# Routing block 0 before blocks 1 and 2 are projected, with its U dots beside their heads

### What is the reference?

```python
h = x @ w_in                                     # q, k, v of 8 differential and 8 stick-breaking heads
mixed = concat(diff_attention(...), stick_breaking_attention(...))
x = layer_norm(ALPHA * x + mixed @ w_out)        # ln1
# PEER: product-key routing to 16384 experts, 8 heads, 16 experts a head
q = x @ peer_w_q
s1, i1 = top_k(scores of q against 128 keys of half 0, 16); s2, i2 = the same for half 1
top, pos = top_k(s1[:, None] + s2[None, :], 16); eidx = index of the expert of each
g = softmax(top)
act = gelu(einsum('nd,nhkd->nhk', x, peer_u[eidx])) * g
x = layer_norm(ALPHA * x + einsum('nhk,nhkd->nd', act, peer_v[eidx]))   # ln2
```

### Which lines change?

The eight heads are gone through twice. First for block 0 alone: the tokens are TensorE's stationary operand and the weights of q and k move in matmuls of 512 columns; the rows are turned by transposes for the scores. Then block 0's output projection, ln1, queries and the first two of its four choices of experts. Then the heads again for blocks 1 and 2, with the weights in a ring of four chunks. So all of `w_in` is loaded, rounded and split twice (another 50 MB). Beside each head of the second pass, six U dots of block 0 run, from three row buffers; 84 of the dots lie ahead of ln1 of blocks 1 and 2, and 140 instead of 128 ahead of the hot stretch. Choices 2 and 3 of block 0 follow heads 1 and 3 of the second pass. The loops over heads on the chip become unrolled code. The last stretch, in which U dots and V rows alternate, starts at dot 180 instead of 176.

```diff
+FIRST_SLOTS = (4, 0, 1)
+DOTS_A_HEAD = 6
+DOTS_BESIDE_HEADS = H * DOTS_A_HEAD
+DOTS_TO_RESIDUALS = 84
+DOTS_WITH_CHOICE = 4
+CHOICES_AT = {1: 2, 3: 3}
+DOTS_BEFORE_HOT = H * K + 3 * DOTS_WITH_CHOICE
+DOTS_BETWEEN_BLOCKS = 6
+def dots_at_token(b, n):
+    return DOTS_BEFORE_HOT + b * (P // HOT_PER_DOT + DOTS_BETWEEN_BLOCKS) + n // HOT_PER_DOT + 1
...
-            with sp.Fori(1, H - 1) as h:
+            for j in range(4):
+                load_rows(1, j)
+            for half in range(2):
+                load_v(1, half)
+            for half in range(2):
+                load_x(1, half)
+            for h in range(1, H):
                 load_past(h, (0, 1))
-                load_qk(h + 1)
+                if h + 1 < H:
+                    for j in range(4):
+                        load_rows(h + 1, j)
+                    for half in range(2):
+                        load_v(h + 1, half)
                 load_past(h, (2, 3))
...
-                pool.wait_ge(u_dotted, u_ahead(i) + 1 + EARLY_SLOTS)
+                slot, before = u_slot(i), u_before(i)
+                if before is not None:
+                    pool.wait_ge(u_dotted, before + 1)
+                elif slot in FIRST_SLOTS:
+                    pool.wait_ge(query_done[0], 16)
+                    pool.wait_ge(rows_stored, 32 * H)
+                else:
+                    pool.wait_ge(w_used, 2 * ALL_UNITS)
...
+            def project_rows(h, between={}):
...
+                    n = h * UNITS + u
+                    pe.wait_ge(w_low_ready, n + 1)
+                    if h == 0 and u % 2 == 0:
+                        pe.wait_ge(x_low_ready, u // 2 + 1)
+                    if u == 0 and h > 0:
+                        pe.wait_ge(rows_copied, h)
+                    out = rows_ps.rearrange("p (s n) -> p s n", s=4)
+                    for t in (2 * u, 2 * u + 1):
+                        high = w_high[n % HIGH_UNITS[0]].rearrange("p (s t n) -> p s t n", s=4, t=2)[:, :, t % 2, :]
+                        pe.matmul(out, x_high[0][:, t, :], high, start=(t == 0), stop=False)
+                        pe.matmul(out, x_low[0][:, t, :], high, start=False, stop=False)
+                        mm = pe.matmul(out, x_high[0][:, t, :], w_qk_low[:, :, t, :], start=False, stop=(t == DT - 1))
+                    mm.then_inc(w_used, 1)
+                    if u in between:
+                        between[u]()
...
+            def project_qk1(h, s):
...
+                for u in (2 * s, 2 * s + 1):
+                    n = h * UNITS + u
+                    pe.wait_ge(w_low_ready, ALL_UNITS + n + 1)
+                    if h == 0 and s == 0 and u == 0:
+                        pe.wait_ge(x_low_ready, 2 * X_PARTS)
+                    out = item_bank(s)[:, 0:T1]
+                    for t in range(8):
+                        at = slice(t * P, (t + 1) * P)
+                        high = w_high[n % HIGH_UNITS[1]][:, at]
+                        low = w_ring_low[n // 2 % W_RING][:, u % 2 * UNIT + t * P:u % 2 * UNIT + (t + 1) * P]
+                        d = u % 2 * 8 + t
+                        pe.matmul(out, high, x_high[1][:, d, :], start=(d == 0), stop=False)
+                        pe.matmul(out, high, x_low[1][:, d, :], start=False, stop=False)
...
-            for s in range(4):
-                project_qk(0, s)
-            for b in range(NB):
-                project_v(0, b)
+            project_rows(0)
+            project_v0(0)
             pe.wait_ge(pool_init, POOL_CONSTS)
-            with pe.Fori(0, H - 1) as h:
-                own_scores(h)
-                project_qk(h + 1, 0, {2 * j: partial(stream_scores, h, j) for j in range(STREAMS)})
-                project_qk(h + 1, 1, {1: partial(past_scores, h)})
-                project_qk(h + 1, 2)
-                project_qk(h + 1, 3)
-                turn(h)
-                project_v(h + 1, 0)
-                values(h, 0)
-                project_v(h + 1, 1)
-                values(h, 1)
-                project_v(h + 1, 2)
-            def project_out(grp, g, slot, banks, between={}):
+            turn_rows(0)
+            for h in range(H - 1):
+                own_scores0(h)
+                for j in range(STREAMS):
+                    stream_scores(h, j)
+                project_rows(h + 1, {1: partial(past_scores, h)})
+                project_v0(h + 1)
+                turn_rows(h + 1)
+                turn(0, h)
+                for kind in range(2):
+                    values0(h, kind)
...
+            for s in range(2, 4):
+                project_qk1(0, s)
+            for u in range(4):
+                project_v1(0, u)
+            for h in range(H - 1):
+                own_scores1(h)
+                for s in range(4):
+                    project_qk1(h + 1, s)
+                turn(1, h)
+                for kind in range(2):
+                    if kind == 0:
+                        project_v1(h + 1, 0)
+                        project_v1(h + 1, 1)
+                    values1(h, kind)
+                project_v1(h + 1, 2)
+                project_v1(h + 1, 3)
...
-            choose(0, 0)
...
-            dots_and_choice(0, 0, 1)
-            dots_of(1, 0, 2)
-            add_residual(1, 0, out_banks(0), 4)
-            dots_of(1, 2, 4)
-            add_residual(1, 1, out_banks(1), 2 * 4)
-            dots_of(1, 4, 9)
-            add_residual(1, 2, out_banks(2), 3 * 4)
-            dots_of(1, 9, 13)
-            add_residual(1, 3, out_banks(3), 4 * 4)
+            normalise(0)
+            for u in range(4):
+                low_chunk(0, u)
...
+            dve.wait_ge(rows_stored, 32 * H)
+            choose(0, 0)
+            choose(0, 1)
+            for u in range(8, UNITS):
+                low_chunk(0, u)
+            for u in range(4):
+                low_chunk(1, u)
+            def attend1(h):
+                ahead = h + 1 < H
+                more = h * DOTS_A_HEAD
+                read_scores(1, h)
+                if ahead:
+                    low_chunk(h + 1, 4)
+                    low_chunk(h + 1, 5)
+                dots_upto(more + 1)
+                weigh_probs(1, h)
+                if ahead:
+                    low_chunk(h + 1, 6)
+                    low_chunk(h + 1, 7)
+                add_suffixes(1, h)
+                dots_upto(more + 3)
+                if ahead:
+                    low_chunk(h + 1, 8)
+                    low_chunk(h + 1, 9)
+                dots_upto(more + 4)
+                if ahead:
+                    low_chunk(h + 1, 10)
+                    low_chunk(h + 1, 11)
+                dots_upto(more + 5)
+                for p in range(PLACES):
+                    if (h - 1) * DOTS_A_HEAD < (p + 1) * K <= h * DOTS_A_HEAD:
+                        weigh(p)
+                dots_upto(more + 6)
+                if h + 2 < H:
+                    for u in range(4):
+                        low_chunk(h + 2, u)
+            for h in range(H):
+                attend1(h)
+                if h in CHOICES_AT:
+                    choose(0, CHOICES_AT[h])
+            assert done[0] == DOTS_BESIDE_HEADS
+            normalise(1)
+            dve.wait_ge(rows_loaded[1], 16)
+            for n, upto in enumerate((56, 64, 72, 78)):
+                add_residual(1, n, out_banks(n), OUT_ORDER_1.index((n, 3)) + 1)
+                dots_upto(upto)
             ln1_moments(1)
-            dots_of(1, 13, 14)
+            dots_upto(81)
             ln1_shift(1)
...
-            dots_and_choice(2, 0, 2)
-            dots_of(3)
-            dots_and_choice(4, 0, 3)
-            for j in range(3):
-                dots_and_choice(5 + j, 1, j)
-            choose(1, 3)
+            dots_upto(PLACES * K // 2)
+            choose(1, 0)
             weigh(H - 1)
-            i = H * K
+            for j in range(1, 4):
+                dots_and_choice(H * K + j * DOTS_WITH_CHOICE, 1, j)
+            assert done[0] == DOTS_BEFORE_HOT
+            i = DOTS_BEFORE_HOT
```

More of the change, by code:

```diff
@@ L36 @@
 T = NB * P
+T1 = 2 * P
 H = 8
@@ L111, with count @@
 GROUPS = ((0,), (1, 2))
+def count(grp, h, per, n=0):
+    return per[0] * h + n if grp == 0 else per[0] * H + per[1] * h + n
+ONCE = (1, 1)
+PER_BLOCK = (1, 2)
+SCORES_READ = (2, 4)
+SUFFIXES = (1, 2)
+PROBS = (2, 4)
+QK_COPIES = (3, 5)
+V_COPIES = (1, 2)
+WT_COPIES = (1, 2)
+O_COPIES = (2, 2)
 OUT_ORDER = ((0, 0), (1, 0), (2, 0), (0, 1), (1, 1), (2, 1), (0, 2), (0, 3), (1, 2), (1, 3), (2, 2), (2, 3),
              (3, 0), (3, 1), (3, 2), (3, 3))
+OUT_ORDER_1 = ((0, 0), (0, 1), (1, 0), (1, 1), (2, 0), (2, 1), (0, 2), (0, 3), (1, 2), (1, 3), (2, 2), (2, 3),
+               (3, 0), (3, 1), (3, 2), (3, 3))
 LANES = 4
@@ L188, in build @@
[L188 to L196, removed]
+        LATER = 5504
@@ new lines, in build @@
+        qk1 = cut(5 * T1).rearrange("p (s n) -> p s n", s=5)
+        v_new1 = cut(2 * 256).rearrange("p (b n) -> p b n", b=2)
+        attention1 = taken[0]
```

(230 more changed lines are left out.)

897 lines of the change are left out of this document (499 added, 398 removed).

### What did one profiled run look like?

How to read it: one execution, slowest core, us unless ns; L and a number is a source line. 1 busy time by engine, 2 the same in 40 slices (tenths; PEclk the granted TensorE clock), 3 DMA queues, 4 the chain that set the end, 5 groups by cost and what they waited for, 6 DMA issues and landing times.

```text
span 2547.1 us, 29215 instructions
## 1 busy us (share of the span) xinstructions
PE 2322.3 (91%) x11802; PEld 1684.3 (66%) x11802; DVE 1466.0 (58%) x2342; ACT 379.7 (15%) x657; POOL 662.5 (26%) x470
## 2 busy tenths in 40 slices
PE   8999999988988958777799799999999999999992
PEld 8999999956734847777799698644444444444441
DVE  3333333343676778678669396255555555555658
ACT  3333333331101101000023131000000000000001
POOL 2000000000131545222103213143333434434321
PEclk9999999998998979999999899999999999999996
DMA  6433343365996999999999999999999999999994
GB/s 256 144 138 140 140 144 144 144 242 212 382 418 270 401 387 405 421 422 421 419 356 366 418 396 389 381 418 414 417 419 410 419 408 412 418 412 421 388 410 205
DMA packets 129924, 861.41 MB, mean 338 GB/s; under 512 B 14752, under 2 KB 14880, under 8 KB 33824
## 3 DMA queue, kind: packets, MB, share of 16 engines
q1 hardware_dynamic: 63360, 425.88, 42.1%
q0 software_dynamic: 56960, 408.97, 39.2%
q10 hardware_dynamic: 9504, 25.17, 2.5%
HBM read 833.75 MB, written 26.21 MB: 338 GB/s over the span
## 4 chain that ended last, share of the span: by engine, by line
DMA 45%; PE 40%; DVE 9%; issue 3%; POOL 2%; ACT 1%; DVEq 0%; ACTq 0%; SPq 0%; POOLq 0%
DMA scratch<-peer_v,idx_v 26%; PE bank L1271 10%; DMA cache<-u_tiles 10%; DVE scratch L1676 5%; PE bank L1113 4%; PE bank L991 4%; PE bank L992 3%; PE bank L995 3%; DMA arena<-peer_u,idx_u 3%; PE bank L1254 3%; DMA scratch<-peer_u,idx_u 3%; DMA ln_rows<-u_tiles 3%; PE bank L1140 2%; PE bank L1013 2%; PE bank L1009 2%
## 5 line engine op out<-in xcount | busy, mean ns | idle before, releaser
L1615 DVE CUSTOM_DVE_ANT_0 arena<-arena,x 128x2048 f32<-128x2048 f32 x220 | 501.0, 2285 | 140.7 <-DMA arena<-peer_u,idx_u 140.7
L1676 DVE SCALAR_TENSOR_TENSOR scratch<-scratch,gate 128x2048 f32<-128x2048 f32 x112 | 263.3, 2351 | 373.7 <-DMA scratch<-peer_v,idx_v 373.3
L596 POOL DMA_INDIRECT arena<-peer_u,idx_u x220 | 312.1, 1419 | 549.3 <-DVE dots L1615 507.5
L611 POOL DMA_INDIRECT scratch<-peer_v,idx_v x112 | 228.6, 2041 | 466.2 <-DVE scratch L1676 443.9
L1271 PE MATMUL bank<-scratch,cache 128*128 128x128 f32 x2048 | 246.1, 280 | 60.7 <-DMA cache<-u_tiles 60.7
L1271 PEld LDWEIGHTS bank<-scratch,cache 128*128 128x128 f32 x2048 | 237.5, 195 | 67.6 <-DMA cache<-u_tiles 67.6
L1271 PE MATMUL bank<-scratch,ln_rows 128*128 128x128 f32 x2048 | 241.2, 277 | 37.1 <-DMA ln_rows<-u_tiles 35.2
L1327 DVE TENSOR_TENSOR arena_rounded<-arena,w_high 128x1024 fp32r<-128x1024 f32 x96 | 113.8, 1222 | 266.5 <-ACT w_high L678 266.4
L1271 PEld LDWEIGHTS bank<-scratch,ln_rows 128*128 128x128 f32 x2048 | 233.0, 192 | 43.3 <-DMA ln_rows<-u_tiles 41.4
L1294 PE MATMUL bank<-ln_rows,scratch 128*128 128x512 f32 x512 | 230.1, 592 | 0.7 <-ACT scratch L856 0.7
L1294 PE MATMUL bank<-cache,scratch 128*128 128x512 f32 x512 | 230.0, 592 | 0.0
(11 more groups left out here) (212 smaller groups left out, 2991.5 us busy)
## 6 DMA issues: line engine op xcount, KB each, us to landing
ln_rows<-u_tiles SPq DMA_DIRECT2D x64, 1024.0 KB, 14.8
cache<-u_tiles SPq DMA_DIRECT2D x64, 1024.0 KB, 14.4
ln_rows<-peer_v SPq DMA_DIRECT2D x64, 1024.0 KB, 9.6
cache<-peer_v SPq DMA_DIRECT2D x64, 1024.0 KB, 9.0
arena<-w_heads SPq DMA_DIRECT2D x32, 1024.0 KB, 4.9
arena<-w_out SPq DMA_DIRECT2D x24, 1024.0 KB, 7.9
arena<-w_heads SPq DMA_DIRECT2D x8, 2048.0 KB, 8.6
arena<-w_q SPq DMA_DIRECT2D x16, 1024.0 KB, 9.2
```

The costliest lines, as they stand in the source:

```text
L596: pool.indirect_dma_start(out=u_row[u_slot(i)], out_offset=None, in_=peer_u, in_offset=bass.IndirectOffsetOnAxis(ap=idx_u[:, p % 2, k:k + ...
L611: pool.indirect_dma_start(out=v_row[slot], out_offset=None, in_=peer_v, in_offset=bass.IndirectOffsetOnAxis(ap=idx_v[:, q % 2, k:k + 1], a ...
L1615: dve.tensor_tensor_reduce(u_row[slot], u_row[slot], x1[:, 0 if p < H else 2, :], 1.0, 0.0, ALU.mult, ALU.add, dots[:, p % 2, k:k + 1]).th ...
L1676: dve.scalar_tensor_tensor(out=residual2, in0=v_row[slot], scalar=coef[:, GROUPS_DENSE + q, k:k + 1], in1=residual2, op0=ALU.mult, op1=ALU ...
```

### What were the times without the change?

| | before |
|---|---|
| time, median of three | 2551.59 us (2551.17 to 2554.25) |
| span of the profiled execution | 2547.1 us |
| TensorE busy | 2322.3 us (91%) |
| VectorE busy | 1466.0 us (58%) |
| ScalarE, GpSimd busy | 379.7, 662.5 us |
| DMA moved | 861.41 MB, 338 GB/s over the span |

### Did it help?

Slower: a run takes 3.7% more time than it did.

The changed kernel takes 2643.49 us (median of four runs, 2637.69 to 2654.48) beside 2551.38 us before: 92 us longer, a ratio of 1.0368 (95% interval 1.0342 to 1.0393). The profiled execution has a span of 2641.2 us, 94 us over the one before.

A forecast was written before the change was run, and what follows sets the result against it. It took TensorE to bound the first 520 us and last 890 us, transfers from 640 us to the hot stretch; +115 - 90 - 38 = -13 us gave 2538 us, 8 in 10 between 2465 and 2610.

The forecast's parts named there:

- +115 us for the second pass over the heads: Heads: two passes of 34 and 44 us a head replace one of 62; 128 us, about 115 after overlap.
- -90 us for 36 gathers: Before the hot stretch: 36 gathers leave the transfer-bound stretch, 38 MB at 420 GB/s, saving 90 us.
- -38 us for transfers: From 640 to 971 us: block 0's earlier choices bring transfers from 372 towards 420 GB/s; most of 38 us returns.
- the 62 us of the prediction: Old kernel's heads: one head for all blocks takes 62 us, from 12 split units, 29 in 150 us.
- an estimated 34: First pass: the attention chain, no longer hidden behind matmuls, interleaves with the splits; 34 us a head against 21 by columns.
- 44: Second pass: VectorE has 15 us of splits, 14 of dots, some 8 of attention; 44 us a head against 41.
- The reason given for the first pass: First pass: scores, minimum, exponent, suffixes, transposes and values interleave with splits instead of hiding behind 62 us of matmuls.
- The one on the slow side: Both passes: in-order ScalarE and VectorE chains take 38 and 50 us a head, 80 us more, near 2618; slower 0.41.
- The one on the fast side: Both passes: heads keep to TensorE's pace and the time ends near 2475 us; faster in all 0.50.

### Why was the prediction wrong?

The prediction was 13 us less than before, from +115 us for the second pass over the heads, -90 us for 36 gathers moved out of a stretch that transfers bind, and -38 us for transfers that would then run at their full rate. The time rose by 92 us.

**The main cause.** The heads are gone through twice, and this costs 136 us up to the output projection of blocks 1 and 2, while the dots moved beside the second pass give back only 42 us in the profiled executions: 27 us lost from there to the first tile, 55 won in tiles 0 to 69, 10 in the hot stretch, 4 behind it. 136 - 42 = 94 us, the difference of the spans.

**The step that failed: the worth of a moved gather.** The prediction took 36 gathers of 1.05 MB at 420 GB/s, 90 us or 2.5 us each, out of one long stretch, because the transfers were busy 92 to 101% of the time from 640 to 1271 us. There are two stretches, and they behave differently. In the output projection and the queries of blocks 1 and 2 TensorE was busy 246 of 297 us. With just the first 36 gathers left out of the old kernel, 27 of them in this stretch and the rest before it, it took 19 us less, 0.5 us a gather; the rate fell from 374 to 276 GB/s and the stretch shortened by 18 us. A busy share near one said that the queues held work, not that the work set the end. In tiles 0 to 69 gathers and tiles do share the rate: the changed kernel has 25 gathers there instead of 55, and the stretch is 55 us shorter, by the two traces 1.8 us a gather. But then TensorE is busy 258 of its 279 us, and little more can come back: with 12 more dots taken out of it the stretch took 265 us, and the time of the kernel didn't change. And the first of the two stretches got no relief at all: it holds 76 gathers instead of 71.

The rows that the prediction read set a bound on what could return. From 640 to 1271 us TensorE was idle for 49 + 70 = 119 us (331 - 282 and 300 - 230), and the prediction took 90 + 38 = 128 us back from there: more than all of it, at the clock that was granted.

**The 38 us for idle transfers did not come back either.** From 815 us to the first tile the changed kernel moved 374 GB/s, the figure before too, over 322 instead of 295 us. VectorE, in program order, had 36 dots ahead of ln1, and TensorE waited 61 us for ln1; before, its three longest waits there were 31, 8 and 7 us. This wait is no slip of the order that could be taken out by itself: with these 36 dots moved behind ln1 it fell to 7 us and the time rose by 69 us, because the choices of blocks 1 and 2 came later and TensorE then waited 72 us for the gelu of the tiles (14 of the 69 us arose earlier, in the first pass). With 18 of them moved the time rose by 29 us.

**The price was near, 136 for 115 us, and partly by luck.** A head of the old kernel took 64.6 us (148.96 to 213.57 us between two heads' row minima), not the 62 us of the prediction: 21 us less in all. The first pass takes 37.5 us a head for an estimated 34, 28 us more; the second 41.1 us for 44, 23 us less; and each of its two heads with a choice of experts 58.8 us, 35 us more, for which the prediction had no term of its own. Together 8 x 37.5 + 8 x 41.1 + 2 x 17.7 = 664 against 8 x 64.6 = 517 us, +147 us, less 11 us at the ends. The dots are not what costs: without them beside the heads the second pass was 8 us shorter, and the kernel 142 us slower.

**The reason given for the first pass was only half of it.** The prediction named the chain through splits, exponents and transposes. With four of a head's twelve splits cut to almost nothing a head still took 37.5 us, at a mean granted clock of 0.73. In the first pass of the changed kernel TensorE's clock was granted 0.82 of full speed on the mean, in the old heads 1.00. It fell twice a head: after a wait of 2.1 us, and in the values of the streams, narrow matmuls of 16 columns behind a wait of 1.2 us; it was still at the lower level in the streams' scores. The old order had set the narrow scores between wide matmuls, and TensorE never waited more than 0.3 us in its heads. With filling matmuls put in the holes three of six heads kept the full clock and took 33.8 us, the estimate, and three didn't and took 42 to 43 us. The Trainium skill, TensorE: Matmul & The Clock Gate, section What's actually happening, gives the clock two levels, 1.2 and 2.4 GHz, the lower one being the default and the higher one released by activity; the trace agrees as to the two levels, 0.50 and 1.00.

**The two sides named in the prediction.** The one on the slow side (38 and 50 us a head, 2618 us) had the right sign and mostly the wrong reason: the first pass did take 37.5 us a head, but the second 41.1, so the price was 21 us above the forecast and not 80, and 86 of the 128 us of return were missing. The one on the fast side, 2475 us, doesn't follow from the prediction's own figures: heads at TensorE's pace, 21 + 41 us, would cost no more than the 62 us of the old ones, and without the 115 us the sum is 2423 us.

### What carries over to other kernels?

A transfer share near one in a stretch isn't yet a price per byte: leave the bytes out in one run, or look which wait ends last there, before counting them as time. And compare what is to come back with the time that TensorE is idle there, which bounds it as long as TensorE's own work and clock stay. Work that is moved into a slack place pays only for what waited for it at the old place, so weigh it against what the move itself adds to the path, here a second split and load of all weights. And in programs whose engines run in order, one engine's queue of small tasks can hold another's buffers far downstream: both moves of dots past ln1 shortened the wait in sight, from 61 to 7 and 21 us, and made another of 72 and 48 us some 200 us later.

### What did the hardware show that was not expected?

- The first pass's heads came in fixed steps: 37.5 us in the changed kernel and with a third of VectorE's splits cut, and 37.7 or 40.8 us in the kernels with the dots moved behind ln1, whose first pass is the same code. A head's time followed where in it the clock fell: with 230 matmuls each, 33.8 us at a granted clock of 1.00, 42.0 us at 0.80 and 43.3 us at 0.76.
- A TensorE that hardly waits does not always keep its clock. In the kernel with filling matmuls it fell from 1.00 to 0.50 at 148 us; in the 13 us before this TensorE waited 0.3 us at the longest, and in the last 3 us it ran matmuls of 16 columns, with one of 256 columns behind every fourth and two of 128 columns between. The windows of that kernel from 142 to 150 us:

```profile
142.00:144.00 2.00, 2.00 (x20) 2.00 (x19) 0.00 (x0) 1.33 (x5) 0.31 (x1) 1.00 0.67 141
144.00:146.00 2.00, 1.72 (x15) 1.52 (x15) 0.00 (x0) 0.58 (x2) 0.25 (x1) 1.00 0.80 303
146.00:148.00 2.00, 2.00 (x20) 2.00 (x19) 0.00 (x0) 0.00 (x0) 0.00 (x0) 1.00 0.53 217
148.00:150.00 2.00, 2.00 (x14) 2.00 (x12) 0.00 (x0) 0.00 (x0) 0.00 (x0) 0.56 0.00 0
```

  This points to the narrow matmuls besides the waits. But three other heads of the same kernel held it over the same sequence, and how much of such work is too much no run shows.
- A gather of 1 MB took longer from issue to landing the more the other transfers moved, by the medians of those whose buffers lie in `arena`: 9.8 us beside the second pass at 271 GB/s in all, 17.1 us in tiles 0 to 69 of the changed kernel at 380 GB/s, 22.4 us in the same tiles of the kernel before at 412 GB/s. The Trainium skill, DMA: Bandwidth & Descriptors, section Issuing engines are not separate DMA queues, says that transfers of all issuing engines interleave on the same 16 DMA engines; these medians agree with it.
